# Value products two units sooner, layer norm's transposes in the score bank, and two weight slots moved up in the order

### Which function is being tuned?

```python
h  = rmsnorm(x, norm1_g)                       # x (512, 2048) float32
u  = h @ w_in                                  # 2048 -> 5120: value|gate, q|k|v
a  = silu(layernorm(dwconv31(val * sigmoid(gate))))          # (512, 1024)
b  = mix of dilated window attentions, 8 heads of 128, QK-norm, ALiBi
x  = x + concat([a, b]) @ w_out                # 2048 -> 2048
h2 = rmsnorm(x, norm2_g)
g, v = split(dwconv3(h2 @ w_up))               # 2048 -> 11264
x  = x + (silu(g) * v) @ w_down                # 5632 -> 2048
```

### What was edited?

The first group of four heads gets its last score at unit 68 instead of 70 and the last turn of its probabilities at 71 instead of 72; its value products stand at units 71, 71, 72, 72 instead of 73, 73, 74, 74, and the products are read out of their bank (`attn_o`) at unit 73 instead of 74. Layer norm's forward transposes at units 71 and 72, which used that bank, now use the score bank and wait for the fourth head's maximum; the value products wait for the second half of `q_rows` instead of for layer norm's rows. The two slots that lie in the value rows' memory (`S_V_HIGH`, `S_V_LOW`, which wait for the first group's products) move from places 6 and 7 to places 3 and 4 of the slot order. All arithmetic and all sizes stay as they are.

```diff
-SLOT_ORDER = [0, 1, 2, 4, 5, S_V_HIGH, S_V_LOW, S_CONV, 3, S_KEY_ROWS, 6, 7, 8, 9, S_KEY_HIGH, S_KEY_LOW]
+SLOT_ORDER = [0, 1, S_V_HIGH, S_V_LOW, 2, 4, 5, S_CONV, 3, S_KEY_ROWS, 6, 7, 8, 9, S_KEY_HIGH, S_KEY_LOW]
...
-        SCORE = [[64, 65, 66, 70], [75, 76, 77, 78]]
-        PROBS = [[66, 68, 70, 72], [77, 78, 79, 82]]
-        PV = [[73, 73, 74, 74], [81, 82, 84, 87]]
+        SCORE = [[64, 65, 66, 68], [75, 76, 77, 78]]
+        PROBS = [[66, 68, 70, 71], [77, 78, 79, 82]]
+        PV = [[71, 71, 72, 72], [81, 82, 84, 87]]
+        PV_OUT = [73, 87]
...
-                if u == PV[b][-1]:                                    # ScalarE, VectorE
+                if u == PV_OUT[b]:
...
-                        activate(conv_rows[0:QROWS, NCOL * m:NCOL * (m + 1)], attn_o[0:QROWS, :], ACT.Copy,
+                        activate(conv_rows[0:QROWS, NCOL * m:NCOL * (m + 1)], score[0:QROWS, :], ACT.Copy,
...
                         if m == 0:                                    # TensorE, LN_TURN
-                            pe.wait_ge(q_rows_ready, 2)
+                            pe.wait_ge(max_ready, HB)
...
-                            last = nc.tensor.transpose(attn_o[0:QROWS, P * t:P * (t + 1)], conv[:, KC * m + t, :], ident)
+                            last = nc.tensor.transpose(score[0:QROWS, P * t:P * (t + 1)], conv[:, KC * m + t, :], ident)
...
                             if b:                                     # TensorE, PV
                                 pe.wait_ge(swish_done, KC)
                             else:
-                                pe.wait_ge(conv_rows_ready, 2)
+                                pe.wait_ge(q_rows_ready, 2)
```

More of the change, by code:

```diff
@@ L920, in attention @@
                         head(b, hh)
-                if u == PV[b][-1]:
+                if u == PV_OUT[b]:
                     dve.wait_ge(heads_high_ready, b + 1)
```

### Where does the old version spend its time?

How to read it: one execution, slowest core, us unless ns; L and a number is a source line. 1 busy time by engine, 2 the same in 40 slices (tenths; PEclk the granted TensorE clock), 3 DMA queues, 4 the chain that set the end, 5 groups by cost and what they waited for, 6 DMA issues and landing times.

```text
span 706.5 us, 8470 instructions; the slowest of 8 cores (700.9 to 706.5 us)
## 1 busy us (share of the span) xinstructions
PE 672.8 (95%) x3008; PEld 453.8 (64%) x3008; DVE 587.5 (83%) x850; ACT 554.1 (78%) x878; POOL 0.2 (0%) x4
## 2 busy tenths in 40 slices
PE   9998999999999999999989999999999888889887
PEld 5776777777778887655556666566665545445543
DVE  3668679998977655689989999999998888888986
ACT  4863958888777555679999999999997878778874
POOL 0000000000000000000000000000000000000000
PEclk9999999999999999999999999999999999999999
DMA  8995675555744699999999999999999999999993
GB/s 231 323 325 186 221 247 187 173 186 182 228 138 169 210 329 321 312 332 335 346 348 335 341 332 346 342 338 336 341 344 343 339 334 340 342 339 330 346 337 110
DMA packets 29383, 203.91 MB, mean 289 GB/s; under 512 B 3419, under 2 KB 3419, under 8 KB 5467
## 3 DMA queue, kind: packets, MB, share of 16 engines
q1 hardware_dynamic: 29341, 203.37, 85.7%
HBM read 202.83 MB, written 0.52 MB: 288 GB/s over the span
## 4 chain that ended last, share of the span: by engine, by line
PE 45%; DMA 28%; DVE 17%; ACT 6%; issue 2%; SPq 1%; ACTq 0%; DVEq 0%
DMA w_raw<-w_up_dram 19%; DVE w_low L789 13%; PE acc L1096 9%; PE acc L1098 8%; PE acc L1097 8%; DMA w_raw<-w_in_dram 5%; DMA w_raw<-w_down_dram 5%; PE side L1096 4%; PE side L1098 4%; PE side L1097 4%; ACT w_high L502 4%; PE acc L1323 2%; DVE up_conv L935 1%; ACT up_conv L502 1%; ACT up_middle_tap L502 1%
## 5 line engine op out<-in xcount | busy, mean ns | idle before, releaser
L789 DVE TENSOR_TENSOR w_low<-w_raw,w_high 128x1024 fp32r<-128x1024 f32 x374 | 439.7, 1219 | 83.8 <-ACT w_high L502 81.5
L502 ACT ACTIVATE w_high<-w_raw 128x1024 fp32r<-128x1024 f32 (+1 forms) x378 | 383.8, 1056 | 91.7 <-PE acc L1098 37.8
L1096 PE MATMUL side<-w_high,h_high 128*66 128x512 f32 (+1 forms) x448 | 178.5, 398 | 10.2 <-DVE w_low L789 10.1
L1097 PE MATMUL side<-w_low,h_high 128*66 128x512 f32 (+1 forms) x448 | 176.2, 393 | 0.0
L1098 PE MATMUL side<-w_high,h_low 128*66 128x512 f32 (+1 forms) x448 | 175.9, 393 | 0.0
L1096 PEld LDWEIGHTS side<-w_high,h_high 128*66 128x66 f32 (+1 forms) x448 | 62.7, 140 | 59.7 <-DVE w_low L789 25.1
L1096 PE MATMUL acc<-w_high,h_high 128*128 128x512 f32 x240 | 95.0, 396 | 3.3 <-DVE w_low L789 3.3
L1098 PE MATMUL acc<-w_high,h_low 128*128 128x512 f32 x240 | 94.3, 393 | 0.0
L1097 PE MATMUL acc<-w_low,h_high 128*128 128x512 f32 x240 | 94.2, 393 | 0.0
L1098 PEld LDWEIGHTS side<-w_high,h_low 128*66 128x66 f32 (+1 forms) x448 | 62.7, 140 | 40.9
L1323 PE MATMUL acc<-w_high,hidden_parts 128*128 128x512 f32 x176 | 73.8, 420 | 12.3 <-DVE w_low L789 12.2
(11 more groups left out here) (144 smaller groups left out, 506.6 us busy)
## 6 DMA issues: line engine op xcount, KB each, us to landing
w_raw<-w_up_dram SPq DMA_DIRECT2D x88, 1024.0 KB, 28.4
w_raw<-w_down_dram SPq DMA_DIRECT2D x43, 1024.0 KB, 31.8
w_raw<-w_in_dram SPq DMA_DIRECT2D x39, 1024.0 KB, 6.6
w_raw<-w_out_dram SPq DMA_DIRECT2D x16, 1024.0 KB, 11.3
x_first<-x_t_dram SPq DMA_DIRECT2D x4, 512.0 KB, 10.5
x_raw<-x_t_dram SPq DMA_DIRECT2D x4, 512.0 KB, 21.3
w_raw<-w_in_dram SPq DMA_DIRECT2D x2, 512.0 KB, 9.2
w_raw<-w_down_dram SPq DMA_DIRECT2D x2, 512.0 KB, 30.6
```

What stands on the lines that cost most here:

```text
L502: return nc.scalar.activation(*args, **kwargs)
L789: v.tensor_tensor(w_low[:, u % SPLITS, :], raw(u // 2)[:, HALF * half:HALF * (half + 1)], w_high[:, u % SPLITS, :].bitcast(F32), ALU.subtr ...
L1096: mm(bank, high(j), wh, start=first and j == 0, stop=False)
L1097: mm(bank, high(j), wl, start=False, stop=False)
```

### How long did it take before?

| | us |
|---|---|
| median of 3 runs (lowest, highest) | 711.89 (711.39, 743.23) |
| profiled execution | 708.29 |
| its span (slowest core) | 706.5 |
| span of the eight cores | 700.9 to 706.5 |
| TensorE busy | 672.8 (95%) |
| VectorE busy | 587.5 (83%) |
| ScalarE busy | 554.1 (78%) |

### What was expected?

The prediction took the start and bytes of the long load stream, gated by TensorE at 283 us, to set the end. Its terms, 6.2 - 6.2 = 0, give or take 1 us, gave 711.3 us, range 707.5 to 714.5.

### What happened to the run time?

The edit cost 0.55% of the run time.

| | before | changed |
|---|---|---|
| median of 6 runs | 711.48 us | 714.48 us |
| lowest, highest | 709.96, 743.23 | 713.65, 715.93 |
| profiled execution, its span | 708.29, 706.5 | 715.93, 714.2 |

The ratio is 1.0055, interval 1.0043 to 1.0067: the changed kernel is 0.55% slower, about 3.9 us. Some executions of the kernels in this study are of a slower kind, as the 743.23 us here, and the ratios leave them out; the two medians above, of which the first includes it, stand 3.0 us apart. The two profiled executions stand 7.6 us apart, since that of before is faster than all six runs and that of after is the slowest of its six, so the two spans are not subtracted here; stretches inside them are.

The account below looks back on a forecast made before the run.

Parts of the forecast that it names:

- Step 1: From 236 us on: DMA engines nearly full, about 340 GB/s; the end set by the load stream's start and bytes.
- Step 2: DMA standstill, 224 to 232 us: two chunks fill it, 6.2 us of transfers done early, not kept at the end.
- Step 3: Unit 82's last turn: SyncE issues residual rows and 58th chunk only at 283 us, unmoved; TensorE's own sum zero.
- The way to slower that the prediction named: Units 68 to 71: fourth head's softmax beside weight splits delays TensorE, unit 82 and stream about 2.5 us; 714.4 us.

### Why was the prediction wrong?

The prediction was no change, 711.3 us, with 714.5 us as its upper bound. The kernel became 0.55% slower (0.43% to 0.67%), with a median of 714.48 us; that this lies just below the upper bound is no merit, since the range was drawn around a sum of zero.

**The main cause, outright.** Moving the first four heads' products from units 73 and 74 to 71 and 72 makes TensorE come 4.1 us later to the last turn (transposition) of probabilities, in unit 82: 84.0 us behind the first such turn, in unit 66, instead of 79.9 us, on every core. SyncE's load of the residual rows waits for that turn, and all later weight loads stand behind it in order; from there to the end it takes 420 to 428 us in every kernel whose time is used. With the products and the slot order put back (the score, the turn and the bank left as changed) the kernel took 1.0010 (1.0000 to 1.0020) of the time of before, and with the slot order alone put back 1.0068 (1.0043 to 1.0093), so it is the products.

**Step 1: what bounds the kernel. Right.** The prediction said that the end is set by the start of the long load stream and its bytes, and that this start hangs on unit 82. How much longer TensorE takes to unit 82's turn than before, as a share of 711 us, lies within the interval of the measured ratio for seven of the eight kernels that have one (0.58% for 1.0055, 0.12% for 1.0010), and just below it for the eighth (0.70%, interval 0.72% to 1.08%).

**Step 2: the early transfers are not kept. Right, but for a size.** The prediction had the weight slots in the value rows' memory open near 225 us, and their two loads fill the stretch up to 232 us in which the DMA engines stand still. These loads were issued at 230.25 us (before: 239.02 us), and from 228 to 232 us nothing was moved. The prediction took unit 72 to start at 221.8 us as before, but the products in unit 71 push it back themselves, by 2.7 us, and so do the 0.4 us wait and the low clock there, 1.6 us. With the old slot order the changed kernel took 1.0068 (1.0043 to 1.0093), against 1.0055 (1.0043 to 1.0067) with the new one: no difference that can be measured. Either way all loads that can be issued are issued before SyncE comes to its wait for unit 82's turn (at 274 us in the changed kernel), and with the new order what was loaded early came back as idle time of the DMA engines by then (share 0.25 from 268 to 272 us, before 0.97).

**Step 3: "TensorE sets 283 us and that does not move". This is the step that failed.** The prediction put the term for TensorE at nothing, since the change moves its work and removes none, and since it was busy throughout; it measured 4.1 us. Being busy all the time says that nobody made it wait in the old order. It does not say how much room the others had. Unit 73's work on ScalarE and VectorE begins with the split of unit 77's weights, which cannot begin before unit 72's last matmul frees the buffer. Behind it, in order, stand `q_low`, the products' own read-out, the key root and the scaling of `k_rows` (2.29 us): 6.5 us from unit 72's end. Before, two blocks of products, 2.7 and 2.6 us, stood in units 73 and 74 on TensorE, and `k_rows` was ready 3.9 us ahead of its turns. Without them TensorE is there 5.9 us behind unit 72's end and waits 0.65 us for `k_rows` and then 1.1 us for layer norm's rows, which VectorE scales after them. The products were the cover.

What shows it: with all products in unit 72 and none in 71 the two waits stayed at 0.6 and 1.1 us; with layer norm's transposes ahead of the products they stayed too. So they do not come from what stands ahead of unit 73, which was my first account. With half of the products in unit 74 both were gone on all eight cores (a wait of 1.3 us for the low part of the products' read-out came in their place). With the split of unit 77 taken to the end of unit 73's work, and TensorE's order left alone, the wait for `k_rows` went, that for layer norm's rows fell to 0.4 us, and the ratio fell from 1.0055 to 1.0026 (1.0016 to 1.0036). Cores with the same clock gained 1.55 us of the 4.1. The rest of that gain is luck of the clock as far as is known: only three of the eight cores had a low stretch in the profiled execution of that kernel, all eight in the changed one's.

The prediction could have seen it: the trace of before shows `k_rows` finished at 234.92 us against turns at 238.83 us. Room of 3.9 us under a move that takes away 5.3 us of cover is a wait of about 1.4 us for `k_rows`. It measured 0.65 us, since `k_rows` came 6.5 us behind unit 72's end and not 7.1 us as before; the 1.1 us for layer norm's rows come on top. VectorE kept its order: the key root's input was ready at 235.99 us, and its first operation there started at 239.12 us, behind the split and the two small operations ahead of it. The Trainium skill, "TensorE: Matmul & The Clock Gate", in the table at its head, has ScalarE's and VectorE's queues as strictly first in, first out; this trace agrees for VectorE.

**The terms of the 4.1 us.** Waits of 0.4 us (the products' bank still held the last query products, which ScalarE had to read), 0.65 and 1.1 us: 2.2 us. A stretch at half clock: 1.6 us, the difference between 84.0 and 82.4 us on cores of one kernel with and without it. About 0.3 us is left. By an estimate from the rows it belongs to the waits: a wait is counted from the end of the matmul ahead of it, 0.39 us long, while in the stream the next matmul starts 0.23 us behind it, so the waits for `q_rows` and `k_rows` cost 0.16 us more each. With the products and the slot order put back it was 80.5 against 79.9 us, but that is another loss: 0.5 us of it stand at layer norm's transposes of unit 72 and the wait behind them (0.86 us against 0.36 us before and 0.39 us in the changed kernel).

**The way to slower that the prediction named.** It gave 714.4 us, close to what came, and its path, unit 82 and the stream behind it late because TensorE waits, is the one that was taken. But its cause was the fourth head's softmax or a late split in the short units 68 to 71. TensorE had no wait in units 68 to 70, and its only one in 71, 0.4 us, was for the last query rows. With the products and the slot order put back, that softmax, its earlier turn and the score bank together cost 0.1%. The time was near by luck.

**What stays open.** Why the clock falls. It fell in the last products of unit 71 or right behind them on all eight cores of the changed kernel, and on no core of the kernel before around units 73 and 74, where blocks as long stood. With layer norm's transposes ahead of the products, the 0.4 us wait ahead of the block was gone and the clock still fell there on six of eight cores, so that wait is not its cause. With the products in units 72 and 73 it fell on all eight cores behind a wait of 2.0 us in unit 74, and with products in 73 and 74 but the score, the turn and the bank kept as changed it fell on one core. With all products in unit 72, 48 in one block of 5.3 us and more, it fell on all eight cores in the block or right behind it, though TensorE waited for nothing in the 10 us ahead of it or in it. So no wait is needed for it; in that block the short matmuls were enough. Why a block of 2.7 us does it in unit 71 and almost never in the other units was not found.

### What carries over to other kernels?

An engine that is always busy tells what the old order was worth, not what may be moved: before taking work out of a stretch, read how long ahead of their use the other engines' results are ready there, and compare this room with what is taken away. In a software pipeline, a split or copy that runs some steps ahead waits for the step that frees its buffer, and everything behind it in that engine's order inherits this start; here that made a chain of 6.5 us from unit 72's end to the scaled keys. Transfers done early were worth nothing here ahead of a wait that a compute engine ends; what counted was when it ended.

### What was not expected of the hardware?

TensorE's granted clock fell to 0.50, the lower of its two levels, although its longest idle time in the 10 us before was 0.4 us. What it did right before the fall in the changed kernel was the block of 24 products of 66 columns, 0.11 us from start to start, with a weight load of 128 columns for each; on core 7 it fell during the 21st of them. With the 48 products of all four heads in one block it fell on all eight cores, without any idle time of TensorE in the 10 us before. One such stretch cost 1.6 us, and it came in steps: the distances of the cores of one kernel lie 1.6 us apart (80.85 and 82.4 us; 82.4 and 84.0 us; 83.4 and 85.0 us), with nothing between; one core with three times as long a low clock had 87.2 us. The Trainium skill, "TensorE: Matmul & The Clock Gate", under "Part 1: The HAM clock gate", says that the throttled state is the default and that the clock follows how busy TensorE has been of late, at two levels. The two levels agree with these rows (0.50 and 1.00). The clock of an engine that the profile has as fully busy fell too: on the changed kernel's core 7 TensorE was 100% busy from 219 to 223 us, at a mean clock of 0.57.
